# Prompt attention of a hybrid decoder layer: TensorE's order of logits, turns and values in each step

### What does this kernel compute?

```python
def attend_selected(q, k_sel, v_sel, sel_idx, q_pos, rel_bias):
    dist = q_pos[None, :, None] - sel_idx
    bias = rel_bias[t5_bucket(dist)]
    logits = einsum('bthd,btkhd->bthk', q, k_sel) * HEAD_DIM ** -0.5
    logits = logits + swapaxes(bias, -1, -2)
    logits = where(valid[:, :, None, :], logits, -inf)
    p = softmax(logits, axis=-1)
    return einsum('bthk,btkhd->bthd', p, v_sel)
```

### Which lines change?

In the loop of TensorE's list, `values(s - 1)` moves from ahead of `turn_p(s)` to behind it, and behind `inverses` where step s ends a tile. The waits inside the functions stay what they are, and the lists of the other engines are not changed.

```diff
             for s in range(1, NSTEP):
                 if s + 1 < NSTEP:
                     logits(s + 1)
-                values(s - 1)
                 turn_p(s)
                 if tile_ends(s):
                     inverses(STEPS[s][0])
+                values(s - 1)
             values(NSTEP - 1)
```

### Where does the old version spend its time?

The page is one execution under the profiler, slowest core; times in us unless marked ns, Lnnn a source line. Parts: engine busy times, 40 slices in busy tenths (PEclk is TensorE's granted clock), DMA queues, the critical chain, the costliest instruction groups (busy, mean ns, idle before and its releaser), DMA issues.

```text
span 1650.6 us, 31449 instructions
## 1 busy us (share of the span) xinstructions
PE 1602.4 (97%) x12464; PEld 1512.0 (92%) x12464; DVE 1104.1 (67%) x1871; ACT 747.8 (45%) x1327; POOL 686.1 (42%) x455
## 2 busy tenths in 40 slices
PE   5999999999999999999999999999999999999998
PEld 5998669999989997776999999999999999999997
DVE  5693686898885557652541398655555799888776
ACT  6333646556624648653223345444444433333332
POOL 6222008412211134315543423444444677777672
PEclk8999999999989999999999999999999999999999
DMA  6132061322943105036624434654443655554433
GB/s 174 58 129 66 20 102 62 99 95 87 163 108 120 56 24 182 27 98 229 220 80 139 122 101 154 190 171 170 144 145 123 219 191 170 170 170 144 144 93 106
DMA packets 170324, 209.11 MB, mean 127 GB/s; under 512 B 27538, under 2 KB 114546, under 8 KB 170130
## 3 DMA queue, kind: packets, MB, share of 16 engines
q1 hardware_dynamic: 170178, 207.10, 41.4%
HBM read 148.28 MB, written 58.78 MB: 125 GB/s over the span
## 4 chain that ended last, share of the span: by engine, by line
PE 49%; DVE 3%; issue 1%; ACT 0%; POOL 0%; DMA 0%; ACTq 0%; DVEq 0%; POOLq 0%
PE psum L139 16%; PE psum L141 16%; PE psum L140 16%; DVE db_lo L3635 1%; PE psum L3025 0%; DVE view_at L3680 0%; PE psum L3121 0%; DVE view_at L3665 0%; DVE view_at L3685 0%; POOL view_at L3414 0%; DVE view_at L3631 0%; DMA hid_dram<-view_at 0%; DVE view_at L3628 0%; PE psum L3050 0%; DVE b_lo L3525 0%
## 5 line engine op out<-in xcount | busy, mean ns | idle before, releaser
L139 PE MATMUL psum<-db_hi,da_hi 128*128 128x264 f32 x896 | 255.0, 285 | 5.7 <-DVE view_at L3665 2.9
L139 PE MATMUL psum<-b_hi,ua_hi 128*128 128x264 f32 x896 | 255.9, 286 | 1.9 <-DVE psum L3583 1.9
L141 PE MATMUL psum<-db_hi,da_lo 128*128 128x264 f32 x896 | 255.4, 285 | 0.0
L140 PE MATMUL psum<-db_lo,da_hi 128*128 128x264 f32 x896 | 255.3, 285 | 0.0
L141 PE MATMUL psum<-b_hi,ua_lo 128*128 128x264 f32 x896 | 255.0, 285 | 0.0
L140 PE MATMUL psum<-b_lo,ua_hi 128*128 128x264 f32 x896 | 254.7, 284 | 0.0
L3424 POOL TENSOR_TENSOR ua_lo<-view_at,ua_hi 128x512 fp32r<-128x512 f32 x99 | 137.5, 1392 | 178.6 <-ACT ua_hi L3229 178.3
L211 POOL TENSOR_TENSOR w_lo<-view_at,w_hi 128x2048 fp32r<-128x2048 f32 (+1 forms) x18 | 81.5, 4526 | 295.9 <-ACT w_hi L205 295.8
L139 PE MATMUL psum<-h_hi,w_hi 128*128 128x352 f32 x600 | 195.5, 326 | 0.0
L140 PE MATMUL psum<-h_lo,w_hi 128*128 128x352 f32 x600 | 193.1, 322 | 0.0
L141 PE MATMUL psum<-h_hi,w_lo 128*128 128x352 f32 x600 | 193.0, 322 | 0.0
(11 more groups left out here) (421 smaller groups left out, 4031.3 us busy)
## 6 DMA issues: line engine op xcount, KB each, us to landing
hid_dram<-view_at SPq DMA_DIRECT2D x112, 264.0 KB, 2.1
view_at<-hid_dram SPq DMA_DIRECT2D x56, 528.0 KB, 3.8
view_at<-w_in SPq DMA_DIRECT2D x18, 1024.0 KB, 6.3
view_at<-w_up SPq DMA_DIRECT2D x16, 1024.0 KB, 6.2
view_at<-w_down SPq DMA_DIRECT2D x32, 512.0 KB, 6.4
gate_dram<-view_at SPq DMA_DIRECT2D x48, 176.0 KB, 2.2
view_at<-gate_dram SPq DMA_DIRECT2D x16, 528.0 KB, 4.6
view_at<-cache_k SPq DMA_DIRECT2D x32, 256.0 KB, 4.3
```

What stands on the lines that cost most here:

```text
L139: nc.tensor.matmul(out, lhs[0], rhs[0], start=start, stop=False, skip_group_check=more)
L140: nc.tensor.matmul(out, lhs[0], rhs[1], start=False, stop=False, skip_group_check=more)
L141: return nc.tensor.matmul(out, lhs[1], rhs[0], start=False, stop=stop, skip_group_check=more)
```

### What were the times without the change?

| | us |
|---|---|
| median of three runs | 1650.87 |
| the profiled execution | 1652.44 |
| its span | 1650.6 |
| TensorE (PE) busy in it | 1602.4 (97%) |
| VectorE (DVE) busy | 1104.1 (67%) |
| ScalarE (ACT) busy | 747.8 (45%) |
| GpSimd (POOL) busy | 686.1 (42%) |
| the stage of the prompt's attention | from about 618 to 733 us of the span |

### What was predicted before the run?

TensorE's own queue was taken as the bound, with order deciding. Terms 5.0 + 1.7 + 4.2 + 3.8 + 3.1 + 0.25 - 1.6 = 16.45 us took the profiled 1652.4 to 1668.9; median 1.6 lower, forecast 1667.4, range 1658 to 1678.

### Faster or slower?

Run time went up by 1.1%.

| | before | changed |
|---|---|---|
| median, us | 1650.77 (4 runs) | 1668.34 (4 runs) |
| range of the runs, us | 1648.71 to 1654.72 | 1664.68 to 1674.65 |
| ratio to before, 95% interval | 1 | 1.0112 (1.0086 to 1.0138) |
| span of the profiled execution, us | 1650.6 | 1662.9 |
| stage: first logits to first matmul of the next stage, us | 733.14 - 618.58 = 114.56 | 746.23 - 614.77 = 131.46 |

A forecast was written before the change was run, and what follows sets the result against it.

The forecast's parts named there:

- step 1: Opening of the stage: values(0), 1.9 us, now stand behind the fourth group's wait for four exps; +1.9 us.
- step 3: Opening of the stage: the same as step 1 with values(2), 1.0 us, and a chain 0.2 later; +1.2 us.
- step 4: VectorE's last multiply of a tile ends late, delaying a copy that the turns' second group needs; +0.25 us.
- inverses, steps 5, 9, 13: Ends of tiles with three groups: inverses wait to reuse the bank of the step's first group; together 3.8 us.
- tile 6, steps 14 to 16: The fourth group of turns waits 1.45 us in each step for ScalarE's copy, less 0.1 of today; 4.2 us.
- step 17: Turns of tile 6, exps of tile 7: fourth group waits 1.70, inverses 0.2, less 0.24 of today; 1.7 us.
- steps 18 to 20 with the end: Tile 7: fourth groups wait 1.70 us each, 5.0 in all; at the end two waits for VectorE go, -1.6.
- The signs named ahead: Copy waits of 1.4 to 1.7 us, some 15 in all; stage 131 to 132 us; tile 7 period 7.4 us.
- a fall in the opening: Opening wait of about 2.9 us likely drops the clock, costing about 1.7 us; no term, 2 us of range.
- second rival: Clock falls in most of eight long waits of tiles 5 to 7: +14 us, 1681 us; chance 0.10.
- first rival: TensorE's waits for copies go and nothing replaces them: gain at most 2.0 us, 1648.9 us; chance 0.08.
- third rival: Only part of the waits appear, row max and exp coming earlier: some -6 us, 1661 us; chance 0.11.

The follow-up runs named there:

- the best kernel: The changed kernel with ScalarE's copies ahead of its exps and inverses behind values(s-1): stage 112.01 us, median 1645.72 us, ratio 0.9975.

### Why was the prediction right, point by point?

Delays of the stage against before, from the start of the logits of each step in the two timelines:

| part | forecast | measured |
|---|---|---|
| step 1 (fourth group behind four exps) | +1.9 | +1.87 |
| step 3 | +1.2 | +1.38 |
| step 4 (late multiply) | +0.25 | +0.14 |
| inverses, steps 5, 9, 13 | 3.8 | 1.08 + 1.24 + 1.45 = 3.77 |
| other steps of tiles 4 and 5 | 0 | 0.00 |
| tile 6, steps 14 to 16 | +4.2 | +4.58 |
| step 17 | +1.7 | +1.67 |
| steps 18 to 20 with the end | 5.0 - 1.6 = +3.4 | 1.68 + 1.80 + 0.01 = +3.49 |
| sum | 16.45 | 16.90 |

- *The mechanism* (the copy bound to the exp, three banks, values as the cover) is shown from both sides: taking the exp away from ahead of the copy makes the stage 16.6 us shorter, and more delay at the same place under the order before costs 4.8 us.
- *No engine becomes the bound*: busy sums hardly differ.
- *The term of tile 6* was 0.4 us short. The wait of 1.45 in each of its three steps is right (693.66 less 690.76 and less the 1.45 of twelve turns), and so is the 0.1 for a wait that existed, in step 14 (its turns are printed with 1.88 us, those of the next two steps with 1.78). What is missing is the cost of the split: behind the wait the last two turns take 0.37 us where they add 0.26 to an unbroken block. 3 x 1.45 + 3 x 0.11 - 0.1 gives the 4.58 measured. The forecast had nothing for it. The lines are those of the kernel before and, below the dots, of the changed one:

```profile
688.86 1.88 PE L2044 MATMUL psum<-view_at,view_at 128*128 128x128 f32 x14
690.67 1.77 PE L2027 MATMUL psum<-view_at,view_at 64*128 64x384 f32 x8
...
690.76 1.53 PE L2044 MATMUL psum<-view_at,view_at 128*128 128x128 f32 x12
693.66 0.44 PE L2044 MATMUL psum<-view_at,view_at 128*128 128x128 f32 x2 [1.37 <-ACT view_at L2160]
694.03 1.53 PE L2064 MATMUL psum<-view_at,view_at 128*64 128x128 f32 x24
```

- *The signs named ahead* came: the periods of tile 7's steps are 7.33 and 7.55 us where 7.4 was given. The waits for ScalarE's copy in the steps that were named add up to 13.3 us; the "some 15 us" were given for both lines in all, where it is 18.6 with the opening and step 5.
- *Step 3 and step 4* were off by +0.18 and -0.11 us; with the 0.38 of tile 6 that is the whole 0.45 between the two sums.
- *The end*: the waits of 1.00 and 0.51 went, and the last block starts 11.8 us behind the last logits by my sum; it is 741.45 plus half of 3.71, some 11.8 behind 731.49.
- *The stage's delay passes whole*: behind the stage the time is the same within 0.8 us. That the total of 18.5 exceeds 16.9 lies within its interval.
- *The clock*: one step was wrong, though it carried no term in the sum, only 2 us of the range. I called a fall in the opening likelier than not. TensorE stood idle for 2.77 us there, the longest wait of the stage, and the clock stayed at 1.00:

```profile
623.00:624.00 1.00, 0.35 (x4) 0.11 (x2) 0.58 (x2) 0.73 (x4) 0.92 (x3) 1.00 0.03 6
624.00:625.00 1.00, 0.00 (x0) 0.00 (x0) 1.00 (x10) 0.67 (x3) 0.92 (x3) 1.00 0.03 6
625.00:626.00 1.00, 0.00 (x0) 0.00 (x0) 1.00 (x7) 1.00 (x6) 0.92 (x3) 1.00 0.02 5
626.00:628.00 2.00, 1.87 (x22) 1.64 (x24) 0.86 (x2) 2.00 (x11) 0.59 (x1) 1.00 0.05 14
...
690.00:746.00 56.00, 44.54 (x444) 32.05 (x440) 28.53 (x51) 24.96 (x46) 9.67 (x14) 1.00 0.10 29
```

  The last line is tiles 6 and 7: seven waits of 1.4 to 1.6 us, TensorE idle a fifth of the time, and no fall. The same holds for the kernel with inverses behind values, whose opening has a wait of 2.79 us. So the second rival did not happen in the executions that were profiled. The other three of the changed kernel show mean clocks of 0.987 to 0.992 over the whole program (0.985 to 0.999 in the runs of the kernel before), and where in the program theirs fell is not known. The rule of the Trainium skill on swings of the clock with short idle spells between PSUM groups (page "TensorE: Matmul & The Clock Gate", section "A second HAM failure mode: psum-queue depth-cycling") is not borne out by these waits: the granted clock stayed at 1.00 through them.
- *The first rival* (nothing takes the place of the waits) is what copies ahead and inverses behind made true; as the code stood, ScalarE's list excluded it. The bound of 4.4 us on any gain held: the best kernel wins 2.55 in the stage.
- *The third rival* needed an earlier row max; its offset moved by 0.01 us.

### What carries over to other kernels?

Before moving a block in one engine's list, ask what its time was covering in the others: here 1.5 to 1.9 us of values hid an exp that stood ahead of a copy, and the move cost nothing only where the buffers did not come round within the step. An engine that is idle (ScalarE, 3.9 us and more ahead of the first exp of each step of tile 7) can still make the full one wait if its list has the wrong thing next: here it paid to put the instructions that free a buffer ahead of those that wait for new data. Two lists that are each as good as the other can be 17 us apart in combination, so change both together, and then the move does win (2.3 us of this stage).

### What did the runs show of the hardware?

- Splitting a block of turns costs TensorE 0.1 us even with no wait printed: sixteen turns take 1.93 us as one block and 2.04 as twelve and four around the values. Behind a wait it is the same (0.37 us for the last two turns of tile 6 in place of 0.26), so whether the change of kind or the break costs it is open.
- From the start of ScalarE's copy of a bank (128x512, some 0.6 us long in the rows) to the first turn that reuses the bank 0.62 to 0.65 us passed, in every run in which TensorE waited for it.
- The clock does not follow the length of one gap alone. At one place TensorE waits 2.0 to 3.4 us in every execution here. The 2.01 us of the execution before were followed by 1.2 GHz for some 3.4 us. In the changed kernel's execution the gap was 2.10 us, in that of the kernel before with copies first 3.20 us, and behind both the clock stayed at 2.4 GHz, as it did after the 2.77 us of the opening. What decides stays open; no run here was made for it. The first two lines are from the changed kernel, the others from the kernel before with copies first:

```profile
229.54 0.36 PE L139 MATMUL psum<-w_hi,h_hi 128*128 128x256 f32 x1 [2.10 <-PEq L332]
230.00:232.00 2.00, 2.00 (x19) 2.00 (x18) 1.43 (x20) 0.00 (x0) 0.16 (x1) 1.00 1.18 112
...
230.10 0.35 PE L139 MATMUL psum<-w_hi,h_hi 128*128 128x256 f32 x1 [3.20 <-PEq L332]
226.00:240.00 14.00, 10.80 (x99) 10.49 (x99) 10.05 (x45) 1.15 (x3) 0.16 (x1) 1.00 1.13 172
```
